# Attention slots: the square of the output row moved ahead of the low query part, and the output scaling moved between the two maxima

**Profile.** The page is one execution under the profiler, slowest core; times in us unless marked ns, Lnnn a source line. Parts: engine busy times, 40 slices in busy tenths (PEclk is TensorE's granted clock), DMA queues, the critical chain, the costliest instruction groups (busy, mean ns, idle before and its releaser), DMA issues.

```text
span 1149.3 us, 15393 instructions
## 1 busy us (share of the span) xinstructions
PE 1088.3 (95%) x5617; PEld 856.5 (75%) x5617; DVE 852.9 (74%) x1208; ACT 679.3 (59%) x1003; POOL 357.0 (31%) x433
## 2 busy tenths in 40 slices
PE   5999999999879998989699999999999999999996
PEld 4999999899758877777567777777777777776674
DVE  6645354353777776767778998988989889888894
ACT  6424132231465654543477787877877878777783
POOL 2323333333431111121304424344344344422221
PEclk8999999999999999999799999999999999999998
DMA  8012030302211122324899999999999999999982
GB/s 246 3 52 58 19 93 1 92 19 92 111 24 42 69 93 92 129 92 145 309 343 376 370 376 378 369 375 376 373 377 376 372 378 356 372 362 363 371 319 65
DMA packets 77404, 253.64 MB, mean 221 GB/s; under 512 B 18833, under 2 KB 43409, under 8 KB 52753
## 3 DMA queue, kind: packets, MB, share of 16 engines
q1 hardware_dynamic: 70160, 235.85, 55.0%
q0 software_dynamic: 7168, 16.79, 6.2%
HBM read 240.03 MB, written 20.97 MB: 227 GB/s over the span
## 4 chain that ended last, share of the span: by engine, by line
PE 49%; DMA 5%; DVE 4%; ACT 2%; issue 1%; POOL 1%; POOLq 0%; ACTq 0%; DVEq 0%
PE banks L2131 10%; PE banks L2133 10%; PE banks L2132 10%; PE banks L2150 5%; PE banks L2152 5%; PE banks L2154 5%; DMA raw<-in_w_gate 3%; PE banks L2107 2%; PE banks L1667 1%; PE banks L1669 1%; PE banks L1668 1%; PE banks L2116 1%; DMA xn_rows<-hn 1%; PE banks L1697 1%; DMA out<-y_sb,table_i 0%
## 5 line engine op out<-in xcount | busy, mean ns | idle before, releaser
L2051 DVE TENSOR_TENSOR wlo<-raw,whi 128x2048 fp32r<-128x2048 f32 x190 | 427.6, 2286 | 44.4 <-ACT whi L2000 44.0
L2000 ACT CAST whi<-raw 128x2048 fp32r<-128x2048 f32 x188 | 353.8, 1911 | 26.6 <-DMA raw<-in_w_gate 15.9
L1982 POOL DMA_INDIRECT out<-y_sb,table_i x32 | 154.9, 4840 | 192.5 <-ACT y_sb L2018 187.6
L2131 PE MATMUL banks<-whi,rT_hi 128*96 128x512 f32 x512 | 206.7, 404 | 2.3 <-DVE wlo L2051 1.4
L2133 PE MATMUL banks<-whi,rT_lo 128*96 128x512 f32 x512 | 202.9, 396 | 0.0
L2132 PE MATMUL banks<-wlo,rT_hi 128*96 128x512 f32 x512 | 201.8, 394 | 0.0
L2133 PEld LDWEIGHTS banks<-whi,rT_lo 128*96 128x96 f32 x512 | 82.9, 162 | 36.4
L2131 PEld LDWEIGHTS banks<-whi,rT_hi 128*96 128x96 f32 x512 | 83.2, 162 | 35.8 <-issue 2.4
L2132 PEld LDWEIGHTS banks<-wlo,rT_hi 128*96 128x96 f32 x512 | 83.5, 163 | 31.7
L1973 POOL DMA_INDIRECT rows<-xn_rows,table_i x30 | 47.0, 1566 | 181.9 <-PE banks L2107 174.3
L874 ACT ACTIVATE qk_sq<-banks 128x256 f32<-128x256 f32 x32 | 12.3, 383 | 128.0 <-PE banks L1525 128.0
(11 more groups left out here) (250 smaller groups left out, 2057.7 us busy)
## 6 DMA issues: line engine op xcount, KB each, us to landing
raw<-in_w_gate SPq DMA_DIRECT2D x64, 1024.0 KB, 21.5
raw<-in_w_up SPq DMA_DIRECT2D x64, 1024.0 KB, 21.3
raw<-in_w_down SPq DMA_DIRECT2D x64, 1024.0 KB, 22.0
c_raw<-in_w_in SPq DMA_DIRECT2D x12, 512.0 KB, 3.8
q_raw<-in_w_in SPq DMA_DIRECT2D x12, 512.0 KB, 6.7
x_stage<-in_x SPq DMA_DIRECT2D x8, 512.0 KB, 6.5
wo_raw<-in_w_out SPq DMA_DIRECT2D x2, 2048.0 KB, 7.6
h_sb<-in_x SPq DMA_DIRECT2D x8, 512.0 KB, 5.0
```

The source lines that it names most:

```text
L1982: pool.indirect_dma_start(out=s.out_rows, out_offset=bass.IndirectOffsetOnAxis(ap=s.table_i[:, e:e + 1], axis=0), in_=s.y_sb[e % 2][:], in ...
L2000: act.copy(s.w_hi[i % HI][:], s.raw[i % RING][:]).then_inc(s.hi_ready, 1)
L2051: dve.tensor_tensor(s.w_lo[i % RING][:], s.raw[i % RING][:], s.w_hi[i % HI][:].bitcast(F32), ALU.subtract).then_inc(s.lo_ready, 1)
L2131: pe.matmul(o, s.rT_hi[e % 2][:, c, :], hi[:, c4, :], start=(c == 0), stop=False)
```

**Starting point.**

- median of 3 runs: 1152.04 us (1150.86 to 1156.34)
- span of the profiled execution: 1149.3 us
- PE busy: 1088.3 us (95%)
- VectorE busy: 852.9 us (74%)
- ScalarE busy: 679.3 us (59%)
- attention slots, 306 to 545 us: PE, VectorE, ScalarE busy: 216.0, 174.9, 127.4 of 239.0 us

**Reference program.**

```python
for i in range(seq // Q_BLOCK):
    ...
    s = jnp.einsum('bqhmd,bkhmd->bhmqk', qb, kb).astype(jnp.float32) * scale
    mask = jnp.arange(end)[None, :] <= (q0 + jnp.arange(Q_BLOCK))[:, None]
    s = jnp.where(mask, s, -jnp.inf)
    p = jax.nn.softmax(s, axis=-1)
    a = p[:, :, 0] - lam * p[:, :, 1]
    outs.append(jnp.einsum('bhqk,bkhd->bqhd', a.astype(v.dtype), vb))
o = jnp.concatenate(outs, axis=1)
o = rms_norm(o, subln_gain) * (1.0 - lambda_init)
```

**Patch.** ScalarE's order in a slot was: round the queries, square h (first slot of a tile), copy the second half of the turned h (second slot), square o, copy the map. It becomes: round the queries, square o, copy half of the turned h, copy the map, square h. The square of o no longer waits for the low query part (but in the last three slots), and instead VectorE's low query part waits for the square. VectorE scales o between the two maxima, no longer behind both.

```diff
             def square_o(g):
                 act.wait_ge(pv_done, g + 1)
-                act.wait_ge(qt_ready, min(g + 4, SLOTS_2))
+                if g + 3 >= SLOTS_2:
+                    act.wait_ge(qt_ready, SLOTS_2)
                 if g >= 1:
                     act.wait_ge(o_squared, g)
...
                 if g + 1 < SLOTS_2:
                     round_qt(g + 1)
+                if g >= 2:
+                    square_o(g - 2)
+                if turn_b_at(g) is not None:
+                    copy_hnT(turn_b_at(g), 1)
+                if g >= 1:
+                    copy_maps(g - 1, 0)
                 if turn_a_at(g) is not None:
                     square_h(turn_a_at(g))
-                if turn_b_at(g) is not None:
-                    copy_hnT(turn_b_at(g), 1)
-                if g >= 2:
-                    square_o(g - 2)
-                if g >= 1:
-                    copy_maps(g - 1, 0)
                 exponent(g, 0)
...
             def low_qt(g):
                 dve.wait_ge(qt_hi_ready, g + 1)
+                if g >= 3:
+                    dve.wait_ge(o_squared, g - 2)
...
                 maximum(g, 0)
-                maximum(g, 1)
                 if g >= 2:
                     scale_o(g - 2)
+                maximum(g, 1)
                 mix(g)
```

**Estimate beforehand.** TensorE was taken to set the pace of the attention slots. Its waits for the map's copy (6.9 us) and the scaled output row (4.3 us) made 11.2 us, some 8 to be kept: 1144 us, range 1138 to 1150.

**Outcome.** Change in run time: -0.39%.

The changed kernel takes 1148.78 us, the median of 15 runs (1146.74 to 1154.82), against 1152.32 us for the kernel before in the same session. The ratio is 0.9961, with a 95% interval of 0.9946 to 0.9976: 0.39%, or about 4.5 us of 1152.3, faster (3.5 us by the two medians). The forecast was 1144 us, with a range of 1138 to 1150.

A forecast was written before the change was run, and what follows sets the result against it.

The forecast's parts named there:

- The cause of the gain: On ScalarE the map's copy stands behind the square of o, which waits 18.1 us in 13 slots for VectorE.
- there TensorE has the output projection to work on, so I count little of it: Slots where VectorE waits for the query rounding (8 times): low part about 0.45 us later, second maximum later still, little cost.
- some 8 of the 11.2 us to be kept: Attention slots: of 11.2 us of TensorE waits, some 8 us are gained and the rest turns into other waits.
- two waits that the forecast added up: TensorE's waits for ScalarE's copy of the map's first part, 6.9 us, and for the scaled output row, 4.3 us.
- The more likely outcome, faster by over 0.5%: Whole kernel: faster by over 0.5%, chance 0.62; within 0.5% had 0.32 and slower 0.06.
- The way to a slower kernel: TensorE waits for the mixed map: about 0.85 us more in 19 of 32 slots, 16 us against 11 gained, about 1157 us.
- That the gain reaches the end: The start of the experts moves with the attention slots, so the slots' gain shows in the whole kernel's time.

**Why the prediction was right in direction and held its range, but was about twice too large.**

**The cause of the gain was named rightly.** The prediction said that the map's copy on ScalarE stood behind the square of o, which waited for VectorE's low query part, and that TensorE stood still for it. With the copy freed, TensorE's wait for it fell from 6.9 us to 0.2 us in the slots, and the middle slots (8 to 23 of the 32), where all of that wait lay and the granted clock was 1.00 before and after, went from 121.36 to 115.85 us. This is the main cause of the measured 0.39%: with only the copy moved ahead of the squares, and nothing else changed, the kernel took 1147.98 us against 1153.64 us, a ratio of 0.9943 (0.9924 to 0.9963). The earlier scaling of o without the earlier square was no help at all: the kernel then took 1177.52 us, ratio 1.0191, with VectorE waiting 21.9 us for the reciprocal root (10.5 us before) ahead of the second maximum.

**The step that failed is "there TensorE has the output projection to work on, so I count little of it".** It was said of the later low query part and the later second maximum. The low query part was a small matter: with the square moved ahead and o scaled behind both maxima, TensorE's wait for the mixed map over all slots went from 1.7 to 2.7 us only. The scaling between the maxima puts 0.40 us ahead of the second maximum, and the second exponent and the mixed map come later with it: in the whole change the wait for the mixed map was 6.9 us, a rise of 5.2 us that used up most of the 6.3 us by which the wait for the scaled o fell (from 10.3 to 4.0 us). These waits lie where the projection doesn't help: from 312.7 to 343.3 us, up to slot 6, TensorE ran no output projection at all, and in the narrow tiles it was not enough in the two slots that waited 1.0 and 1.1 us. With the scaling put back behind both maxima and the rest of the change kept, the kernel took 1143.11 us where the whole change took 1148.42 in the same session (ratios to before 0.9926 and 0.9957).

**The size: "some 8 of the 11.2 us to be kept" became about 4.5 us by the ratio, 3.5 us by the medians.** In the profile the slots as a whole are 3.40 us shorter: the middle slots gained 5.51, and the slots ahead of and behind them lost 1.47 and 0.64. Put another way, TensorE stood still for 5.46 us less, and its own work took 2.06 us longer, at the lower clock. Of the two waits that the forecast added up, that for the copy went from 6.9 to 0.2 us, and what was won of the other, for the scaled o (from 4.3 to 1.1 us in the stretch of 330 to 530 us that the forecast counted), was lost again to the mixed map (from 0.6 to 4.2 us there). With the scaling left behind both maxima the slots are 8.1 and 8.9 us shorter than before in two profiles, though by an estimate from TensorE's busy time in slots 23 to 31 (46.29 us before, 44.72 and 44.79 us here) about 1.5 us of that is the clock, 0.97 against 1.00. The more likely outcome, faster by over 0.5%, did not come about; the median lies near the upper end of the range. That the range held has some luck in it, since the sum counted neither the clock nor the waits ahead of 330 us, where 6 of the 10.3 us for the scaled o lay.

**The clock made the late loss larger than the waits.** Slots 23 to 31 take 3.6 us more in the change than with the scaling put back behind both maxima there (52.62 against 49.02 us). TensorE's idle time accounts for 0.9 us of it. The other 2.7 us are its busy time, 47.48 against 44.76 us for the same 273 matmuls, at a granted clock of 0.94 against 1.00. The prediction took waits alone. The kernel before is no clean base here either: its clock in these slots was 0.97.

**The way to a slower kernel came true in part.** The prediction named it: the mixed map becomes what TensorE waits for, in 19 of 32 slots, for 16 us. (The 19 are 32 less the 13 slots in which the square had waited, but those were counted from 330 us on; over all slots it waited in 14.) TensorE did wait for the mixed map in 6 slots instead of 2, for 6.9 us instead of 1.7.

**That the gain reaches the end** was expected, and the profiles agree within 2 us: in the changed kernel the last query rounding came 2.7 us earlier than before and the span was 1.6 us shorter; with o scaled behind both maxima it came 9.5 us earlier, for a span 10.3 us shorter; with the scaling moved alone 19.5 us later, for a span 20.5 us longer.

**What to carry to other kernels.**

On an engine that works in order, look for the instruction that waits and for the ready one behind it: here one copy of 0.57 us, moved ahead of a square that waited 18.1 us in 13 slots, was worth 0.57% by itself. A move that shortens one chain by lengthening another has to be priced at both ends, slot by slot, and above all in the slots where the engine that sets the pace has no other work to fill the time; here the scaling of o came earlier at the price of the mixed map, and that half of the change cost more than it gave. When two edits come as one, time each alone: here the new order on ScalarE was worth 0.6 to 0.7%, and the earlier scaling cost 1.9% without it and about 0.3% with it. And before two profiles are compared stretch by stretch, look at the granted clock of each stretch: here it moved one stretch of the same instructions by over 2 us.

**What was not expected of the hardware.**

**The clock fell where TensorE stood still for no more than about 1 us at a time.** In the kernel after, TensorE stood still for 1.01 us until 475.70 and for 0.74 us until 477.33, and then the granted clock fell (from and to, length, busy us of PE, PEld, DVE, ACT, POOL, mean granted clock, DMA share, GB/s):

```profile
476.00:480.00 4.00, 3.25 (x14) 2.63 (x13) 3.21 (x9) 2.97 (x8) 1.63 (x4) 0.67 0.32 131
480.00:484.00 4.00, 4.00 (x26) 3.48 (x25) 1.93 (x5) 1.26 (x6) 0.00 (x0) 0.91 0.02 4
```

Between the levels 1.2 and 2.4 GHz, a mean of 0.67 and 0.91 over 4 us each is a loss of at most 0.33 x 4 + 0.09 x 4 = 1.7 us at full speed. A second fall came at 504 to 508 us (0.58), behind waits of 1.08 and 0.96 us. A second profile of the same kernel had the same two waits at the first place, 0.99 and 0.75 us, and kept the full clock there; its falls came later, at 488 to 492 us, behind a wait of 0.50 us until 486.57, and at 502 to 506 us (0.61):

```profile
476.00:480.00 4.00, 3.72 (x19) 2.95 (x20) 3.06 (x9) 2.76 (x7) 0.73 (x2) 1.00 0.32 131
488.00:492.00 4.00, 3.96 (x18) 3.20 (x18) 1.50 (x4) 2.41 (x9) 1.23 (x3) 0.66 0.97 322
```

So over slots 23 to 31 both profiles with the scaling between the maxima have a mean of 0.94, the three with o scaled behind both maxima there 1.00, and the kernel before 0.97. That the longer waits for the mixed map bring these falls about fits the count, but is not shown: in the changed kernel a wait of 2.06 us until 334.89 was followed by the full clock, and with o scaled behind both maxima from slot 23 on a wait of 2.08 us at the same place, ahead of which the two kernels run the same instructions, was followed by a clock of 0.50 over 338 to 342 us.

**GpSimd's instruction grew beside VectorE's.** With the square earlier, three of the 32 first steps of the reciprocal root, on 128 single elements, take 1.03 to 1.12 us, where all 32 took 0.34 to 0.36 us before; the others take 0.34 to 0.49 us. Two of them with what VectorE ran, from the timeline of the kernel after:

```profile
327.27 1.21 DVE L1191 TENSOR_TENSOR wo_lo<-wo_raw,wo_hi 128x1024 fp32r<-128x1024 f32 x1
327.65 1.04 POOL L741 TENSOR_SCALAR o_rstd<-o_ss,eps_o,inv_var 128x1 f32<-128x1 f32 x1 [3.44 <-ACT o_sq L916]
...
333.25 1.28 DVE L1207 SCALAR_TENSOR_TENSOR probs<-probs_m,ratio,probs 128x1024 f32<-128x1024 f32 x1
333.62 1.12 POOL L741 TENSOR_SCALAR o_rstd<-o_ss,eps_o,inv_var 128x1 f32<-128x1 f32 x1 [1.80 <-ACT o_sq L916]
```

Both end 0.21 us behind the VectorE instruction that they began under, 328.69 against 328.48 and 334.74 against 334.53. The Trainium skill, "SBUF — State Buffer", section "Who interferes with whom", says that a VectorE instruction with two inputs in SBUF contends with a GpSimd instruction that reads SBUF; the trace agrees, since both VectorE instructions here read two SBUF tiles. It cost nothing in these two slots: the root was done at 329.32 and 335.39, and VectorE came to the scaling of o, behind its first maximum, at 329.87 and 336.17. In the third, too, the root was done first, at 323.86, and the scaling began at 323.90.
